# A decoder trunk on one core: a new order of the attention stage, with two unread products per wait

## The diff under test

The convolution's features are projected first. The scores, sums and transposes of B and C (SS, num, mq, mk) leave the attention steps and stand ahead of them; the transposes of A's queries and keys go into the steps. C's three groups come first, A's six after them. A's two heads of a group now lie on partitions 0 to 63 and 64 to 127, and their products alternate. B's and C's part of w_out (chunks 3 to 7) is multiplied in steps 7 to 10, and only A's three chunks are left for the end; the norm of A is multiplied into that product's result, in place of y. Each wait for exponentials has two unread products ahead of it where there were three. The other spins stay.

```diff
-W_IN_ITEMS = [(1682, 2194), (2194, 2554), (0, 512), (512, 1170), (1170, 1682)]
+W_IN_ITEMS = [(1170, 1682), (2194, 2554), (1682, 2194), (0, 512), (512, 1170)]
...
-FILLERS = [[["kcT"], [], ["clog"]],
-           [[], ["cPT"], []],
-           [["cO0"], ["cO1"], ["SS0"]],
-           [["SS1"], ["SS2"], ["SS3"]],
-           [["num0"], ["num1"], ["mq0"]],
-           [["mq1"], ["mq2"], ["mk0"]],
-           [["mk1", "mk2"], [], []]]
+FILLERS = [[["qA"], [], []],
+           [["qB"], ["kB"], []],
+           [["comp"], [], []],
+           [["kcT"], ["clog"], []],
+           [["yB"], [], ["cPT"]],
+           [["cO0"], ["cO1"], []],
+           [["yC0"], ["yC1"], []],
+           [["wP00"], [], []],
+           [["wP01"], [], []],
+           [["wP10"], [], []],
+           [[], [], ["wP11"]]]
...
-        ["T3c0", "T3c1", "T4c0", "T4c1", "T0c0", "dqT", "dkvT", "ifT", "params", "T0c1", "uq00", "uq01", "uq10", "uq11",
-         "ukv00", "ukv01", "ukv10", "ukv11", "umT", "mB0", "mB1", "T1ac0", "T1ac1", "T1b", "cmp0", "cmp1", "F01", "hid",
-         "qT0", "qT1", "qT2", "kT0", "kT1", "F23", "comp"]):
+        ["F01", "F23", "T4c0", "T4c1", "params", "T3c0", "T3c1", "dqT", "dkvT", "ifT", "T0c0",
+         "uq00", "uq01", "uq10", "uq11", "ukv00", "ukv01", "ukv10", "ukv11", "umT", "mB0", "mB1", "T0c1", "T1ac0",
+         "SS0", "SS1", "SS2", "SS3", "T1ac1", "num0", "num1", "mq0", "mq1", "mq2", "mk0", "mk1", "mk2",
+         "cmp0", "cmp1", "T1b", "hid"]):
...
                 free("ifT")
+                for c in range(CH):
+                    pe.wait_ge(*is_evacuated(lay, f"T3c{c}"))
...
+                    else:
+                        c, half = int(use[2]), int(use[3])
+                        pe.wait_ge(*has_landed(lay, 5 + half))
                         free(use)
+                        for i in range(5):
+                            m = pe.matmul(bank(use), yT_b[i][:, c * P:(c + 1) * P], w_out_view(half)[:, 3 + i, :],
+                                          start=(i == 0), stop=(i == 4))
...
-                    for c, use in enumerate((f"LA{g}", f"LB{g}")):
+                    uses = (f"LA{g}", f"LB{g}")
+                    for use in uses:
                         free(use)
-                        n = (c + 1) * P
+                    for c in range(CH):
                         for k in range(2):
                             q, kk = operands(g, k)
-                            m = pe.matmul(bank(use)[:, k * n:(k + 1) * n], q[:, c * P:(c + 1) * P], kk[:, 0:n],
-                                          start=True, stop=True)
-                        fill(m, use)
+                            m = pe.matmul(bank(uses[k])[:, c * P:(2 * c + 1) * P], q[:, c * P:(c + 1) * P],
+                                          kk[:, 0:(c + 1) * P], start=True, stop=True)
+                            if c == 1:
+                                fill(m, uses[k])
 
                 def turn_weights(g):
                     free(f"PA{g}")
-                    spin(USE[f"PA{g}"][0], 0, 3)
+                    spin(USE[f"PA{g}"][0], 0, 2)
                     pe.wait_ge(p_exp.sem, p_exp.at(lay, g + 1))
...
-                pe.wait_ge(y_scaled.sem, y_scaled.at(lay, 2))
-                for i in range(4):
-                    free(f"yT{i}")
...
+                pe.wait_ge(yA_ready.sem, yA_ready.at(lay, 1))
+                for use, chunks in (("yA0", (0, 1)), ("yA1", (2,))):
+                    free(use)
+                    fill(turn_y(use, chunks), use)
...
-                        for m in range(KM):
+                        for m in range(3):
                             ins = pe.matmul(bank(use), xT[:, m, c * P:(c + 1) * P], w_out_view(half)[:, m, :],
-                                            start=(m == 0), stop=(m == KM - 1))
+                                            start=(m == 0), stop=(m == 2))
...
-                sigmoid(eo[:, :, :], proj[:, :, O_O:O_O + BW], eo_ready)
-                full("T0c0")
-                evac(proj[:, 0, 0:512], bank("T0c0"), "T0c0")
+                convolved(0)
+                full("T3c0")
+                evac(proj[:, 0, O_BV:O_BV + 512], bank("T3c0"), "T3c0")
                 act.wait_ge(gains.sem, gains.at(lay, 1))
...
-                        release(dve.tensor_tensor(v, v, bank(use), ALU.add), use)
+                        release(dve.scalar_tensor_tensor(v, bank(use), st[:, 40 + c:41 + c], v, ALU.mult, ALU.add), use)
```

More of the change, by code:

```diff
@@ L251, in trunk @@
         y_junk = carve(2, CH, AW, start=conv_at - 2 * CH * AW)
+        yT_at = at[0]
         conv_in = carve(4, CONV_K - 1 + SEQ)
+        yT_b = [carve(SEQ, start=yT_at + i * SEQ) for i in range(3)] + [xT[:, 6, :], xT[:, 7, :]]
         mq_at = at[0]
@@ L278, in trunk @@
         cPT = carve(SEQ, parts=90)
-        rowi, rowf, rowa, rowB, rowu, rowm, rownm = [carve(SEQ, parts=4, start=conv_at + SEQ * i) for i in range(7)]
-        rowe = rownm
+        rowi, rowf, rowa, rowB, rowu, rowm = [carve(SEQ, parts=4, start=sq_at + SEQ * i) for i in range(6)]
+        rowe, rownm = rowm, rowf
         tmpr = carve(4, CH * CHD * 16)
@@ L735, in _ @@
                 pe.wait_ge(*has_landed(lay, 0))
-                for c in range(CH):
-                    project_chunk(f"T3c{c}", 0, C_BV, 2194, c)
+                project_features("F01", 0)
+                project_features("F23", 1)
                 pe.wait_ge(*has_landed(lay, 1))
@@ L740, in _ @@
                     project_chunk(f"T4c{c}", 1, 2194, 2554, c)
+                free("params")
+                pe.wait_ge(att_params, (lay + 1) * (16 * n_att_dmas))
+                settle(pe)
+                fill(pe.transpose(bank("params")[:, 0:48], rows[:, :], ident[0:48, 0:48]), "params")
                 pe.wait_ge(*has_landed(lay, 2))
-                project_chunk("T0c0", 2, 0, 512, 0)
+                for c in range(CH):
+                    project_chunk(f"T3c{c}", 2, C_BV, 2194, c)
                 pe.wait_ge(c_normed.sem, c_normed.at(lay, 1))
@@ L762, in _ @@
                 fill(m, "ifT")
[L765 to L769, removed]
+                pe.wait_ge(*has_landed(lay, 3))
+                project_chunk("T0c0", 3, 0, 512, 0)
                 pe.wait_ge(*is_evacuated(lay, "dqT"))
@@ L822, in _ @@
                     fill(m, f"cmp{s}")
-                pe.wait_ge(*has_landed(lay, 4))
-                project_features("F01", 0)
+                free("T1b")
+                for c in range(CH):
+                    m = project("T1b", 4, 1024, C_BQK, c, at0=c * (C_BQK - 1024))
+                fill(m, "T1b")
                 for s in range(2):
@@ L847, in _ @@
[L847 to L862, removed]
-                def filler(use):
-                    if use == "kcT":
+                def turn_q(use, i, at0):
+                    for c in range(CH):
+                        m = pe.transpose(bank(use)[:, at0 + c * P:at0 + (c + 1) * P], y[:, c, i * P:(i + 1) * P], ident)
+                    return m
@@ new lines, in turn_k, with turn_y @@
+                def turn_k(use, b, at0):
+                    for c in range(CH):
+                        a = C_KV + (b + 1) * 256
+                        m = pe.transpose(bank(use)[:, at0 + c * P:at0 + (c + 1) * P], proj[:, c, a:a + P], ident)
+                    return m
+                def turn_y(use, chunks):
+                    for k, mm in enumerate(chunks):
+                        for c in range(CH):
+                            m = pe.transpose(bank(use)[:, k * SEQ + c * P:k * SEQ + (c + 1) * P],
+                                             y[:, c, mm * P:(mm + 1) * P], ident)
+                    return m
@@ new lines, in filler @@
+                def filler(use):
+                    if use == "qA":
+                        pe.wait_ge(q_normed.sem, q_normed.at(lay, 1))
+                        free(use)
+                        settle(pe)
+                        turn_q(use, 0, 0)
+                        m = turn_q(use, 1, SEQ)
+                    elif use == "qB":
+                        pe.wait_ge(k_normed.sem, k_normed.at(lay, 1))
+                        free(use)
+                        settle(pe)
+                        turn_q(use, 2, 0)
+                        m = turn_k(use, 0, SEQ)
+                    elif use == "kB":
+                        free(use)
+                        m = turn_k(use, 1, 0)
+                    elif use == "comp":
+                        pe.wait_ge(hid_ready.sem, hid_ready.at(lay, 1))
+                        free(use)
+                        settle(pe)
+                        pe.matmul(bank("comp")[0:30, 0:HD], hid_kv[0:HD, 0:30], w_cmp2[0:HD, :], start=True, stop=True)
+                        m = pe.matmul(bank("comp")[0:90, HD:2 * HD], hid_kv[HD:P, :], w_cmp2[HD:P, :], start=True, stop=True)
+                    elif use == "kcT":
@@ L869, in filler @@
                         settle(pe)
-                        m = pe.transpose(bank(use)[0:HD, 0:30], ck, ident[0:30, 0:30])
```

(105 more changed lines are left out.)

549 lines of the change are left out of this document (242 added, 307 removed).

## What the kernel has to compute

```python
h = rms_norm(x, norm1_g[l])
proj = h @ w_in[l]                               # 2554 columns, for groups A, B and C
y_a = nsa_mixer(a_q, a_kv, a_gate, rel_bias, ...)  # A: 6 heads of 64, 2 kv heads; compressed, selected and window branch
y_b = mlstm_mixer(b_qk, b_v, b_if, b_o, ...)       # B: 4 heads of 64; causal conv of 4 taps + silu on q and k, gated sums
y_c = mla_mixer(c_dq, c_dkv, c_kr, ...)            # C: 6 heads of 64 + 32 rope; low-rank q and kv
y = jnp.concatenate([rms_norm(y_a, nsa_out_norm[l]), y_b, rms_norm(y_c, mla_out_norm[l])], axis=-1)
x = x + y @ w_out[l]
x = x + hier_moe(rms_norm(x, norm2_g[l]), ...)     # 32 experts of width 256, two per token
```

## Baseline

| what | before |
|---|---|
| median of three runs | 1064.66 us |
| the profiled execution's own time | 1062.33 us |
| its span in the profile | 1060.5 us |
| TensorE (PE) busy | 920.5 us, 87% |
| VectorE (DVE) busy | 293.7 us, 28% |
| ScalarE (ACT) busy | 263.2 us, 25% |
| GpSimd (POOL) busy | 74.1 us, 7% |
| L694, the unread products | 58.9 us, 224 records |
| L1017, the output projection | 55.4 us, 128 records |
| L950, the logits | 36.0 us, 144 records |
| mean DMA rate | 233 GB/s |

### Profiler output for the unedited kernel

How to read it: one execution, slowest core, us unless ns; L and a number is a source line. 1 busy time by engine, 2 the same in 40 slices (tenths; PEclk the granted TensorE clock), 3 DMA queues, 4 the chain that set the end, 5 groups by cost and what they waited for, 6 DMA issues and landing times.

```text
span 1060.5 us, 15279 instructions
## 1 busy us (share of the span) xinstructions
PE 920.5 (87%) x5104; PEld 545.3 (51%) x5104; DVE 293.7 (28%) x831; ACT 263.2 (25%) x692; POOL 74.1 (7%) x78
## 2 busy tenths in 40 slices
PE   4999888898998888887699989779989988888767
PEld 2558677464554444443355768655645444444333
DVE  3165454134111111111204636522431111111102
ACT  2321433111232222222204223321122222222111
POOL 0004400004000000000000170000400000000000
PEclk9999698899999999998899969789999999999889
DMA  9923400071999999997325070005279999999551
GB/s 271 346 32 117 162 1 1 1 317 40 354 367 420 421 423 421 421 382 252 116 102 126 3 275 2 1 1 208 109 262 370 422 422 422 421 423 421 205 234 40
DMA packets 62343, 247.51 MB, mean 233 GB/s; under 512 B 20425, under 2 KB 22697, under 8 KB 36948
## 3 DMA queue, kind: packets, MB, share of 16 engines
q1 hardware_dynamic: 61020, 242.45, 58.3%
q0 software_dynamic: 704, 2.77, 0.9%
q10 hardware_dynamic: 568, 1.65, 0.4%
HBM read 245.78 MB, written 2.63 MB: 234 GB/s over the span
## 4 chain that ended last, share of the span: by engine, by line
PE 60%; DMA 22%; DVE 6%; issue 3%; ACT 3%; POOL 2%; SPq 1%; ACTq 0%; DVEq 0%; POOLq 0%
DMA ring<-in_moe_w_up 22%; PE PS L1062 14%; PE PS L717 11%; PE PS L1072 6%; PE PS L1017 5%; PE PS L1052 3%; PE PS L1194 3%; PE PS L694 2%; PE PS L950 2%; PE PS L976 2%; PE PS L1078 1%; POOL arena L649 1%; PE PS L730 1%; PE PS L878 1%; PE PS L704 1%
## 5 line engine op out<-in xcount | busy, mean ns | idle before, releaser
L1062 PE MATMUL PS<-ring,arena 128*64 128x256 f32 x2048 | 269.0, 406 | 59.8 <-DMA ring<-in_moe_w_up 49.2
L1062 PEld LDWEIGHTS PS<-ring,arena 128*64 128x64 f32 x2048 | 142.3, 139 | 187.5 <-issue 65.8
L2048 DVE COPY arena<-PS 128x512 f32 x66 | 45.7, 692 | 299.2 <-PE PS L1078 299.2
L1072 PE MATMUL PS<-ring,arena 128*64 128x512 f32 x512 | 120.7, 593 | 1.8 <-ACT arena L1427 1.8
L717 PE MATMUL PS<-ring,arena 128*128 128x512 f32 (+2 forms) x320 | 113.4, 515 | 2.5 <-DVE arena L1554 2.5
L717 PEld LDWEIGHTS PS<-ring,arena 128*128 128x128 f32 x320 | 57.1, 192 | 56.6 <-issue 49.3
L1072 PEld LDWEIGHTS PS<-ring,arena 128*64 128x64 f32 x512 | 35.1, 135 | 50.6 <-issue 39.9
L1424 ACT ACTIVATE arena<-PS 128x128 f32<-128x128 f32 x66 | 18.3, 278 | 171.2 <-PE PS L1062 171.2
L694 PE MATMUL PS<-cst 128*128 128x256 f32 x224 | 58.9, 411 | 1.2 <-ACT arena L1214 1.2
L1017 PE MATMUL PS<-ring,arena 128*128 128x512 f32 x128 | 55.4, 593 | 2.5 <-issue 2.5
L1427 ACT ACTIVATE arena<-PS 128x128 f32<-128x128 f32 x66 | 18.3, 277 | 142.6 <-PE PS L1067 142.6
(11 more groups left out here) (312 smaller groups left out, 898.1 us busy)
## 6 DMA issues: line engine op xcount, KB each, us to landing
ring<-in_moe_w_gate SPq DMA_DIRECT2D x64, 1024.0 KB, 12.4
ring<-in_moe_w_up SPq DMA_DIRECT2D x64, 1024.0 KB, 14.4
ring<-in_moe_w_down SPq DMA_DIRECT2D x64, 1024.0 KB, 10.8
ring<-in_w_in SPq DMA_DIRECT2D x6, 2048.0 KB, 9.3
ring<-in_w_out SPq DMA_DIRECT2D x4, 2048.0 KB, 10.8
ring<-in_w_in SPq DMA_DIRECT2D x2, 2632.0 KB, 12.1
ring<-in_w_in SPq DMA_DIRECT2D x2, 1440.0 KB, 12.2
ring<-in_nsa_cmp_w SPq DMA_DIRECT2D x4, 512.0 KB, 11.3
```

The costliest lines, as they stand in the source:

```text
L1062: ins = pe.matmul(PS[k * WIN:(k + 1) * WIN, u % 3, 0:FE], xw[u % 3][:, m, :], w[:, :, m, k:FE:2], start=(m == 0), stop=(m == KM - 1))
L1072: ins = pe.matmul(PS[k * WIN:(k + 1) * WIN, 4 + u % 3, :], hT[:, f, :], w[:, f, k * 512:(k + 1) * 512], start=(f == 0), stop=(f == 1))
L2048: return dve.tensor_copy(ysT[:, :, bass.ds(o, WIN)].rearrange("p (k j) n -> p k j n", k=2), PS[:, 7, :].rearrange("p (j k n) -> p k j n", ...
```

## Measured

About level: a run takes 0.28% less time than it did.

The changed kernel takes 1059.92 us, the median of 20 runs (1056.23 to 1066.22), against 1064.03 us before (20 runs, 1059.14 to 1067.26). The ratio is 0.9972, with a 95% interval of 0.9958 to 0.9985: 0.3% faster. The prediction was 1041 us.

The account below looks back on a forecast made before the run. One chain per layer, with TensorE pacing the attention stage through short waits and a sinking clock: 28 us off, 16 us back, net 12 us per layer, 24 in all; 1064.7 - 24 gives 1041 us, range 1026 to 1057.

Parts of the forecast that it names:

- The chain of stages: Whole kernel: attention must end before the unchanged expert stage starts, so both layers' attention gains or losses pass to the whole.
- The stands ahead of the steps: Before the attention steps: TensorE stands about 5 us at the first convolution half, 3 us at second half and scores.
- The step that failed: Ahead of the attention stage: moved work and stalls, with freed head transposes counted, cost about 16 us per layer.
- 9 us of moved work: Scores, sums and MLA transposes, some 9 us per layer, leave the attention stage for the projections ahead of it.
- the head transposes: Ahead of the attention stage: freed head transposes, counted within the cost of about 16 us per layer, no own size.
- The steps, forecast 28 us shorter: From first logits to the output projection's end: the stage falls by about 28 us per layer, to 85 us.
- half of the waits and of the low clock: In the attention stage: half of the waits and of the low clock gone, some 6 us per layer.
- The nine unread products: In the attention stage's waits: nine unread products leave, 0.49 us each, 4.4 us per layer.
- The overlap of the logits: In the attention stage: pairs of logits on separate halves of the rows may overlap, 3 to 4 us per layer.
- The tail: Before the output projection: waits of 3.4 and 1.3 us and 3.5 us of transposes shrink to about 3 us, gaining 5.
- The strongest way to the other side: Before the logits: convolution holds ScalarE, VectorE follows late, TensorE stands 30 us per layer at low clock; about 1072 us; slower: 0.06.

## Afterwards

### Why the prediction was wrong

The main cause of the outcome, 1059.92 us against 1064.03 before where 1041 was forecast: the new order makes the attention steps (from the first logits of a layer to the end of its output projection) 18.8 and 21.7 us shorter and the preparation ahead of them 19.5 and 17.8 us longer, in the first and the second layer. In the preparation TensorE stands idle twice, behind ScalarE, which waits in its queue for GpSimd's convolution (5.6 us), and behind VectorE's chain of normalisations and weighed scores (2.9 us), and the work behind the stands takes 7.9 us more per layer at a lower clock. With the convolution's sigmoid and VectorE's chain reordered so that both stands go, and the new order otherwise kept, the preparation took 91.5 and 93.7 us instead of 108.6 and 108.9 and the kernel 1034.07 us (ratio to before 0.9738, 0.9696 to 0.9781).

The forecast was a net gain of 12 us per layer: 28 us off the steps, 16 us onto the preparation. The profiles show a loss of 0.7 us in the first layer and a gain of 3.9 us in the second. Of the 12.7 and 8.1 us that are missing, the slower work behind the stands is 7.9 us each. In the first layer 1.9 us more lie in the first projection, which took 15.97 us in this profile and 14.08 in another of the same code. The other errors are smaller and partly cancel.

Point by point:

- **The chain of stages** held. The prediction said that what the attention stages gain or lose, the whole gains or loses. The sum of preparation and steps over both layers fell by 3.2 us in the profiles (406.0 to 402.8 us), the span by 1.7 us and the medians by 4.1 us. It does not hold to the microsecond: in the kernel of 1034.07 us the sum is 30.5 us less than in the changed kernel and the span 26.8 us, since the unchanged stages of the experts took some 3.6 us more.
- **The stands ahead of the steps** were foreseen: 5 us for the convolution and 3 us more, measured 5.64 and 2.93. Since the wait of 3.4 us ahead of the first logits, which the kernel before had, went away, the preparation's idle time rose by only 5.2 us. The cause of the first stand held too, with one correction: with the third projection copied ahead of the convolution the kernel took 1064.18 us, 4.3 us more, and the wait of 5.5 us then stood at the kv projection. ScalarE's queue as a whole was behind GpSimd, and not one copy.
- **The step that failed: the preparation was priced at 16 us, with each stand priced by its idle time alone** (9 us of moved work, 8 us of stands, less the head transposes). The same 407 records of TensorE took 100.0 us at a granted clock of 0.92, and 90.2 us at 1.00 with the stands gone; in the second layer they took 100.3 us at 0.90 and 92.4 at 0.98. Without the 1.9 us of the first projection, which lies ahead of the stands, that is 7.9 us of slower work behind the stands in either layer, for which the sum had no term. That the forecast of 16 us is only 3.5 and 1.8 us short of the measured 19.5 and 17.8 is in part luck, as other terms were too high. The moved work takes 7 us at the full clock and not 9, and nearly 3 us of head transposes and small products leave, so that TensorE's work in the preparation rose by only 4.5 us (85.7 to 90.2). With the stands filled by 18 unread products per layer and no wait removed, the preparation shortened by 8.1 and 6.8 us, of which 6.2 and 6.5 us lie behind the first projection, and the kernel took 1053.77 us: the low clock costs time by itself. The Trainium skill, in "Perfetto Trace Analysis", section "Matmul Optimizations", says: "The matmul engine dynamically scales power based on utilization, so it's important that matmuls execute back-to-back in batches." The granted clocks of the first preparation here agree with it (0.99 before, 0.92 after, 1.00 with the stands filled).
- **The steps, forecast 28 us shorter, became 18.8 and 21.7 us shorter.** The work that moves out takes 7 us and not 9, which cancels in the net, as it was put too high on both sides. The head transposes that leave the preparation come into the steps, where the sum had no term for them. And the prediction let half of the waits and of the low clock go, 6 us. The clock rose (0.84 to 0.91 and 0.94), but the idle time stayed (13.4 us before and 14.3 us after in the first layer, 13.1 and 14.5 in the second), because the new order has new waits: 2.5 and 1.9 us for the one bank through which all early parts of the output projection go, until VectorE has added the part before; 2.7 us for a bank that a product of A's compression (`hid`) and the first transposed exponentials share; 2.2 and 1.6 us for copies of ScalarE. With each early part added to x at the end of its own step and not in the next, 3 us of the waits for that bank went over both layers, and that kernel took 1051.87 us.
- **The nine unread products, put at 4.4 us per layer, were worth nothing.** With three ahead of each wait in place of two, in the new order, the kernel took 1059.52 us against 1059.92, and the steps were no longer (90.2 us in both layers against 94.1 and 91.2): the products fill waits, and the clock is 0.98 with them in place of 0.91 and 0.94.
- **The overlap of the logits** held. A group of A's logits took 1.57 us at the full clock before and takes 0.93 us, 0.6 us a group and 3.8 us for six, against 3 to 4 us forecast.

```profile
125.70 1.57 PE L950 MATMUL PS<-arena 64*128 64x128 f32 x8
...
170.18 1.53 PE L950 MATMUL PS<-arena 96*128 96x128 f32 x8
```

The two heads' products also alternate between two banks now. That alone is not what gains: C's groups alternate in the same way, but with 96 rows each their two heads cannot lie on separate halves, and they take 1.48 and 1.58 us where they took 1.53. The Trainium skill, in "TensorEngine Tiling (Array Packing)", section "Gotcha 1: PSUM Pressure", says that different row tiles write to different banks; the new order does put a group's two heads into two banks, and no run here has the halves without the banks.
- **The tail** held: the waits and transposes ahead of the last projection took 8.2 us before and were to shrink to 3; now 0.8 us of transposes and a wait of 0.7 us stand there, and the last projection takes 10.6 us in place of 27.7.
- **The strongest way to the other side**, stands of 30 us at a low clock that make the kernel slower (1072 us), named the right engines. Stands and low clock together came to 16.5 us of the 30 per layer (8.6 us idle and 7.9 us of slower work), and so they nearly cancelled the gain instead of turning it over.

Open: how much of the 8 us of the kernel that adds the early parts sooner is the clock of the first preparation, which differed between two profiles of the same code there (103.5 and 108.6 us); why the first projection of the first layer took 14.1 us in some profiles and 16 us in others; and why the steps of the second layer, with the same code, took from 91.2 us at a clock of 0.94 to 95.8 us at 0.89 in the kernels that differ only in the preparation.

### What to carry to other kernels

Work that is moved ahead of a pipelined stage is only free if the engines that feed it are done there: look at each in-order queue for a wait on a slower engine, as ScalarE's on GpSimd here, and put that wait behind all work that others need. Price a stand of TensorE by its idle time and by the clock behind it: here 8.6 us of stands per layer brought 7.9 us of slower work with them. Filling the stands alone made the preparation some 6 us shorter per layer and the kernel 6.2 us faster. Compare the same work in both layers and in several profiles before putting a difference down to a cause: 1.9 us of the first layer lay ahead of both stands. When a stand goes, look for the next wait of the same queue before counting a gain: with one copy put ahead of the slow wait the stand appeared again 19 us later and nothing was gained; with the slow wait behind all copies that TensorE needs, and VectorE's chain started earlier, 26 us were.

### What the runs showed of the hardware

Before, a stand of 3.4 us ahead of the first logits was followed by a stretch at a clock of 0.52:

```profile
109.10:125.00 15.90, 13.84 (x50) 11.55 (x51) 4.64 (x24) 5.23 (x19) 9.30 (x9) 0.52 0.46 192
```

So TensorE had the low one of its two levels (1.2 and 2.4 GHz) for nearly all of those 16 us, though it was busy for 13.8 of them. The low level can also come back without a new stand: behind the stand of 5.6 us of the changed kernel the clock was 1.00 from 76 to 85 us and 0.89 from 85 to 101 us, while TensorE was busy without a break, and with the stand gone or filled the projection there took 14.00 us in place of 15.70. It does not come back each time: in one layer of another kernel the same projection took 14.00 us with the stand of 5.63 us in place. So the same code can meet another clock: the first layer's preparation, with the same waits of 5.6 and 2.9 us, took 108.6 us in one kernel and 103.5 us in another that differs only behind it. And nine more unread products per layer lowered TensorE's busy time, from 79.82 to 77.05 us in the first layer, instead of raising it, and left it nearly as it was in the second, 76.73 and 77.05 us.
